# Two 128x512 filler products ahead of the squares in TensorE's program of a decoder layer

### What is the reference?

```
ada = silu(c) @ w_ada + b_ada            # sh1, sc1, g1, sh2, sc2, g2
h  = rmsnorm(x, norm1_g) * (1 + sc1) + sh1
y  = concat(mLSTM heads, sparse attention heads) @ w_out
x  = x + g1 * y
h2 = rmsnorm(x, norm2_g) * (1 + sc2) + sh2
# PEER: product-key retrieval over 128*128 experts, 8 heads
qry = h2 @ w_q                           # 8 heads, 2 halves of 64
s   = qry . sub_keys                     # top 16 of each half, then top 16 of the sums
a   = <u[expert], h2>;  peer = sum over heads and 16 experts of gate * gelu(a) * v[expert]
out = rmsnorm(x + g2 * peer, final_g)
```

### Which lines change?

TensorE's wait for the first query weights moves ahead of the first four squares, and two fillers are issued between that wait and the squares. `keep_clock` itself stays as it is.

```diff
@@ -1524,8 +1524,9 @@
                                  start=(k == 0 and h == 0), stop=(k == KB - 1), skip_group_check=True)
                 return ins
 
+            pe.wait_ge(S("xq_in0"), 32)
+            keep_clock(2)
             square_sums(0, 4)
-            pe.wait_ge(S("xq_in0"), 32)
             first_queries(0, 2)
             square_sums(4, KB).then_inc(S("sq_sum"), 1)
             first_queries(2, KB).then_inc(S("q_dot"), 1)
```

### Where does the old version spend its time?

How to read it: one execution, slowest core, us unless ns; L and a number is a source line. 1 busy time by engine, 2 the same in 40 slices (tenths; PEclk the granted TensorE clock), 3 DMA queues, 4 the chain that set the end, 5 groups by cost and what they waited for, 6 DMA issues and landing times.

```text
span 374.2 us, 4395 instructions; the slowest of 8 cores (366.7 to 374.2 us)
## 1 busy us (share of the span) xinstructions
PE 277.0 (74%) x1464; PEld 172.9 (46%) x1464; DVE 243.0 (65%) x569; ACT 146.9 (39%) x372; POOL 102.4 (27%) x106
## 2 busy tenths in 40 slices
PE   6989799999999898966539686098563466556654
PEld 2756556577777667856425232063221332222212
DVE  2789696878999897590995446962439843434352
ACT  3533132699376702112654324242322532222223
POOL 2000000252693000054245534045332173350000
PEclk9989999999999998696887689769755585655556
DMA  7999999999996799779999999999999999999980
GB/s 201 358 344 331 349 336 330 337 336 335 336 331 255 239 320 335 275 231 279 345 342 321 348 343 343 340 343 303 320 348 343 343 342 328 348 326 340 333 276 31
DMA packets 18185, 117.53 MB, mean 314 GB/s; under 512 B 2162, under 2 KB 2162, under 8 KB 6258
## 3 DMA queue, kind: packets, MB, share of 16 engines
q0 software_dynamic: 9504, 67.11, 53.7%
q1 hardware_dynamic: 8514, 50.08, 39.7%
q10 hardware_dynamic: 146, 0.07, 0.1%
HBM read 117.00 MB, written 0.26 MB: 313 GB/s over the span
## 4 chain that ended last, share of the span: by engine, by line
DMA 40%; PE 30%; DVE 15%; issue 4%; ACT 4%; another core or an unknown queue 3%; POOL 2%; SPq 1%; POOLq 0%; DVEq 0%; ACTq 0%
DMA ring<-in_experts,expert 14%; DMA ring<-in_experts,half_row 9%; DMA ring_more<-in_experts,expert 7%; PE bank L1224 4%; DMA ada_raw<-in_ada 4%; PE bank L1583 4%; PE bank L1225 4%; PE bank L1226 4%; DMA wa_raw<-in_w_a 3%; DMA wqo_raw<-in_w_qo 3%; DVE ada_raw L820 2%; PE bank L1523 2%; PE bank L1293 2%; DVE dot_junk L1193 1%
## 5 line engine op out<-in xcount | busy, mean ns | idle before, releaser
L1583 PE MATMUL bank<-ring,diag 128*64 128x256 f32 x352 | 67.7, 526 | 48.4 <-ACT diag L789 46.7
L1193 DVE CUSTOM_DVE_ANT_0 dot_junk<-ring,h_tok 128x1024 f32<-128x1024 f32 x44 | 53.1, 1224 | 53.1 <-DMA ring<-in_experts,expert 50.4
L1583 PEld LDWEIGHTS bank<-ring,diag 128*64 128x64 f32 x352 | 35.6, 185 | 82.8 <-issue 79.3
L540 POOL DMA_INDIRECT ring<-in_experts,expert x42 | 45.3, 1078 | 101.2 <-PE bank L1583 53.4
L1583 PE MATMUL bank<-ring_more,diag 128*64 128x256 f32 x160 | 35.2, 569 | 25.6 <-ACT diag L789 25.0
L785 ACT ACTIVATE gelu<-dots 128x1 f32<-128x1 f32 x64 | 12.8, 200 | 86.8 <-DVE dots L1193 83.8
L1193 DVE CUSTOM_DVE_ANT_0 dot_junk<-ring_more,h_tok 128x1024 f32<-128x1024 f32 x20 | 24.2, 1224 | 26.3 <-DMA ring_more<-in_experts,expert 26.1
L1583 PEld LDWEIGHTS bank<-ring_more,diag 128*64 128x64 f32 x160 | 16.8, 198 | 44.4 <-issue 43.3
L540 POOL DMA_INDIRECT ring_more<-in_experts,expert x20 | 21.9, 1096 | 39.2 <-PE bank L1583 31.9
L789 ACT ACTIVATE diag<-half_sum,coef 128x64 f32<-128x64 f32 x64 | 22.2, 347 | 13.3 <-PE bank L1583 11.5
L505 POOL TENSOR_TENSOR wv_lo<-wv_raw,wv_hi 128x512 fp32r<-128x512 f32 x5 | 6.3, 1279 | 75.0 <-DVE qa L898 64.2
(11 more groups left out here) (292 smaller groups left out, 512.0 us busy)
## 6 DMA issues: line engine op xcount, KB each, us to landing
ada_raw<-in_ada SPq DMA_DIRECT2D x8, 1024.0 KB, 15.1
wa_raw<-in_w_a SPq DMA_DIRECT2D x8, 896.0 KB, 11.9
ada_early<-in_ada SPq DMA_DIRECT2D x6, 1024.0 KB, 17.4
wqo_raw<-in_w_qo SPq DMA_DIRECT2D x8, 512.0 KB, 11.3
wout<-in_wout SPq DMA_DIRECT2D x4, 1024.0 KB, 12.7
wq<-in_wq SPq DMA_DIRECT2D x4, 1024.0 KB, 8.7
wg<-in_g SPq DMA_DIRECT2D x4, 1024.0 KB
x<-in_x SPq DMA_DIRECT2D x4, 512.0 KB, 7.5
```

Source lines behind the costliest of these rows:

```text
L540: pool.indirect_dma_start(out=ring_slot(n), out_offset=None, in_=experts, in_offset=bass.IndirectOffsetOnAxis(ap=expert[:, pair, k:k + 1], ...
L1193: V.tensor_tensor_reduce(out=dot_junk[:, n % 2, :], in0=ring_slot(n)[:, 0:D], in1=h2_tok[:, :], scale=1.0, scalar=0.0, op0=ALU.mult, op1=A ...
L1583: ins = mm(y_bank[k][below(half), 0:D // 4], diag[:, n % 2, :], v[:, c], start=(n == 0), stop=(n == SLOTS - 1))
```

### How fast was the old version?

| | us |
|---|---|
| median of 3 runs | 377.41 |
| lowest and highest | 374.26, 386.6 |
| profiled execution | 376.68 |
| its slowest span (cores 2 and 7) | 374.2 |
| its fastest span (core 1) | 366.7 |
| PE busy, core 7 | 277.0 (74%) |
| VectorE busy, core 7 | 243.0 (65%) |
| DMA, core 7 | 117.53 MB, mean 314 GB/s |

### What happened to the run time?

The kernel needs nearly the same time, 0.44% less.

| | before | changed |
|---|---|---|
| median, us | 376.28 (20 runs) | 374.26 (20 runs) |
| lowest, us | 374.26 | 372.36 |
| profiled execution, us | 376.68 | 374.55 |
| slowest span of it, us | 374.2 | 372.1 |

The ratio is 0.9956 (95% interval 0.9937 to 0.9975): the change makes the kernel 0.44% faster, which the twenty runs tell from nothing and which is far under 2%. All ratios here, and the means of spans over many executions further down, are over the fast runs alone (those in which no die ran long at a lower clock), and this ratio is not the quotient of the two medians, which is 0.9946. The median of before is over more runs now and lies 1.1 us under the 377.41 that stood ahead of the prediction.

What follows compares the result with a forecast made beforehand. DMA engines were taken as the bound after the gathers, a late first gather leaving them idle. Slowest span 374.2 - 1.5 = 372.7, plus 2.45 around it, gave 375.2 us; own range 374.0 to 376.5, overall 372.7 to 378.2.

Steps and rivals of the forecast that it cites:

- the slowest core: End of the program: core 3 late next at 373.4 us, 371.3 behind it; slowest span taken as 372.7.
- The moved wait: TensorE's wait for the first query weights, ahead of the squares: already met, load there 15 us early, cost 0 us.
- The fillers' delay: Between transposes and first square: two fillers of 1.01 us each start the square 0.6 us late; bounds 0.3 and 2.5.
- The clock: TensorE, squares and first queries: clock stays at 1.00; first gather 3.25 us earlier on core 7, 3.6 on core 2.
- second rival: Squares and first queries: clock falls anyway and fillers stand on the path, +0.6 us on every core, 377.3 us; chance 0.17.
- What reaches the end: DMA gap, 154 to 168 us: closes by the smaller of earlier gather or gap, 2.9 us core 7, 3.6 core 2.
- rival 1: Spans of the cores: more comes back than the DMA gap, slowest core near 371.0, time 373.5 us; chance 0.14.
- Three: Gathers: an earlier gather buys nothing because the DMA engines are full afterwards, 376.7 us; chance 0.11.
- Four: Weights' load or fillers: the change doesn't do what it says, load late or fillers not fitting, 376.7 us; chance 0.02.

Runs made afterwards that it cites:

- late gather: Changed kernel with five fillers behind the first queries in place of one, delaying key scores and first gather; 378.78 us, ratio 1.0055 to the kernel before.
- the wait alone: Changed kernel without its two fillers, only the wait moved ahead of the squares; 377.64 us, ratio 1.0048, and 1.0023 when run again.
- first set of experiments: Four kernels beside the kernel before on one chip: moved wait without fillers 1.0048, one filler 0.9933, four fillers 1.0000, five fillers behind the queries 1.0055.
- four fillers: Changed kernel with four fillers ahead of the squares in place of two; 376.31 us, ratio 1.0000 to the kernel before.
- second set: Four kernels run beside the kernel before on another chip, among them the moved wait without fillers a second time, ratio 1.0023.
- third set: Four kernels run beside the kernel before on another chip, among them one filler ahead of the squares, 0.9927, and two, 0.9964.
- second run of the changed kernel: The changed kernel, two fillers ahead of the squares, measured again beside one filler on the same chip; 374.75 us, ratio 0.9964 to the kernel before.

### Why was the prediction right, and where a step was off?

The forecast was 375.2 us and 0.4% under before; measured are 374.26 us and 0.44%. The mechanism held: the fillers keep the clock, and the first gather comes earlier. That the sizes fit so well is in part luck. I counted from an execution with five fallen cores, more than the average one seems to have, and two steps, the filler and the slowest core, were priced too high; the two errors partly cancel.

*The moved wait* was put at 0 us. The first queries never waited for their weights; that holds. That the squares would not feel it missed 0.09 us seen in the profile and perhaps more.

*The fillers' delay* was put at 0.6 us, with 0.3 as the lower bound. It was 0.34: the first square came 2.55 us behind the first transpose's start and not 2.21. The step that failed is the price of a filler. I took 1.01 us from the filler of the earlier trace rows to the key scores behind it, and doubled it. Between fillers in a row, and from the last filler to the squares, it is 0.86 us, what the bound from the earlier trace rows said (0.425 a pass). The row from which I took it holds some 0.15 us more, and the late gather shows that this comes once for the whole group and is no wait for VectorE (core 2, two views):

```profile
154.29 4.51 PE L1414 MATMUL bank<-wq,ones 128*128 128x512 f32 x10
158.73 0.45 PE L1553 MATMUL bank<-keys,q_t 64*64 64x128 f32 x8
...
154.82 0.29 DVE L1103 TENSOR_TENSOR q_t<-q_t,bank 128x128 f32<-128x128 f32 x1
```

Five fillers take 4.44 us from start to start, 0.14 more than five times 0.86, though VectorE had the queries ready at 155.11, over 3 us before. At the first gather only 0.24 is left, because the squares find their inputs ready and run without gaps of their own.

*The clock.* "Kept on all eight cores" held, in this profile and in the nine others that have a filler in the wait: 80 cores, none of them at 0.50 during the 24 passes. In the three profiles without one (before, and the wait alone twice) it was 12 of 24. The 3.25 and 3.6 us by which the gather should come earlier on cores 7 and 2 were right but for the 0.36 us of the delay.

The Trainium skill ("TensorE: Matmul & The Clock Gate", HAM oscillation) speaks of waits of 3 to 5 us between groups of products in its example. By that alone the second rival would have been right; the runs decide for this kernel, since 1.22 us of idling among short products let the clock fall and 0.86 us of products in it prevented that.

*What reaches the end.* The gap of the DMA engines closed by its whole 2.2 us in the mean, as worked out. But that a core gets back the smaller of the earlier gather and the gap was too little: in the first set of experiments the span follows the gather one for one. Off was also the slowest core: I let core 3 stay behind at 373.4 and took 372.7, but it ended at 369.5, and the slowest was core 2 at 372.1. Core 3's end was, as rival 1 says, a matter of that execution. Of the 0.9 us between 375.2 and 374.26, 0.4 are that the profiled run of before lay above the median, and the rest has the sign and the size of this step.

*The rivals.* One, that more comes back than the gap, had 373.5 us, and 374.26 lies nearer to it than to the forecast. Its reason, that a late start costs more later, was not shown, since a later gather costs what it is late and no more. Two, that the clock falls anyway, fell. Three, that an earlier gather buys nothing, fell with the late gather. Four did not happen: the four records of the fillers are there, with no idle time ahead of the squares. What I took from the covering loads in the expectation of four fillers was wrong too: next to nothing of the 1.96 us was covered in the mean span.

*Sums.* Three small ones are off in the text of the prediction: 376.68 - 374.2 is 2.48 and not 2.45; half of 2.4 us below rival 1 is 372.3 and not 372.7; and the upper end by its own sum is 378.0 and not 378.2. None of them moves the forecast by 0.1 us.

### What carries over to other kernels?

Look at the granted clock beside the timeline of every core, not only of the slowest: cores that keep it and cores that lose it in the same program price the fall for you, and hint that a small filling may do. How many fall differs between executions, so take the size of the gain from many of them and not from one profile. Fill a wait with the smallest dense product that ends before the wait does, since every filler beyond that delays what is behind it one for one; here one gave at least as much as two, and four gave everything back. And look for where the gain lands, here in the start of the gathers and the busy share of the DMA engines, because the clock was kept with the late gather too and nothing was gained by it.

### What did the runs show of the hardware that I had not expected?

A third level of TensorE's clock. In the second set the records show 0.81 from 142 to 147 us on, for 4 to 16 us, with the wait alone as well as with fillers, so the fillers are not its cause. In the third set it begins near 140 us on some pairs of cores and is still there at 172 us, and on others it begins only near 158 us. It makes 24 query passes 3.38 us in place of 2.84, and on such a core the gather comes 0.9 to 1.7 us later. The Trainium skill ("TensorE: Matmul & The Clock Gate", the peak-current limiter in Part 1) states a clock of 13/16 for a whole die when three of its cores run dense products; 0.81 is that figure. With the fillers behind the squares all four cores of die 1 had it. In the second run of the changed kernel, however, it was two cores of die 0 (windows of cores 0, 1, 2 and 3, in this order):

```profile
144.00:150.00 6.00, 5.93 (x33) 3.95 (x29) 3.69 (x17) 2.05 (x9) 0.00 (x0) 0.81 1.00 320
...
144.00:150.00 6.00, 5.93 (x33) 4.45 (x32) 3.04 (x15) 2.00 (x9) 0.00 (x0) 0.81 0.99 320
...
144.00:150.00 6.00, 6.00 (x45) 5.04 (x43) 4.17 (x20) 1.98 (x9) 0.00 (x0) 1.00 1.03 311
...
144.00:150.00 6.00, 5.88 (x42) 3.79 (x38) 5.83 (x21) 2.43 (x10) 0.00 (x0) 1.00 0.97 315
```

The measurement decides: cores of one die can stand at 0.81 and at 1.00 at the same time. This may be part of why two fillers came out 0.9964 there; it is not shown.
